# A router on raw rows, with scale and shift of the rows done by GpSimd at the start of the first expert job

## The chip, the core and the metric

One core of a Trainium2 chip runs the whole kernel. The metric is device time in microseconds, the median over executions. TensorE multiplies, VectorE (DVE), ScalarE (ACT) and GpSimd (POOL) work elementwise, SyncE (SP) issues the weight transfers.

## What is computed

The reference is a two-layer encoder for 256 tokens of width 1024, all in float32. Each layer is a mixer (recurrence and attention) and a channel mixer, each with a residual and a layer norm behind it. The channel mixer of layer 0 is dense; that of layer 1 sends each token to two of eight experts. The change is at the two places where a norm meets what follows it in layer 1.

```
for l in range(2):
    mix = hybrid_mixer(x, ...)
    x = layer_norm(ALPHA * x + mix, ln1_g[l], ln1_b[l])
    if l == 0: ffn = (silu(x @ wg) * (x @ wu)) @ wd              
    else:                                                      
        logits = x @ router_w + router_b
        top_logit, top_idx = top_k(logits, 2);  top_w = softmax(top_logit)
        ffn[token] = sum of top_w * expert[top_idx](x[token])
    x = layer_norm(ALPHA * x + ffn, ln2_g[l], ln2_b[l])
```

## The kernel before

**Weights.** All weights stream through SBUF as 319 pieces of 128x2048 float32 (1 MB) into a ring of 11 slots, later 16 and a spare (17). SyncE asks for a piece as soon as the slot's former piece has been used (semaphore `used`, two counts per piece). Products with float32 accuracy are made of three fast products: ScalarE copies a half piece (128x1024) into its rounded high part `whi` (three slots), VectorE subtracts to get the low part `low` (both inputs in SBUF; L1515 in `lo_half`, L1868 in `expert_split`), and TensorE does high x high, high x low, low x high (L639 to L641, L832 to L838 for down projections). A piece is 12 such products.

**Jobs.** The expert phase is eight jobs of 33 pieces, in the order `CLASSES = "WNWNWNWN"`. A wide job (128 rows) splits its pieces as above, a narrow job (64 rows) uses them unsplit (L990, L981). The first wide job always takes expert 7, so that its first 17 pieces can be in the ring before the router has decided; the job order of the other experts comes from GpSimd's tables. In a job the pieces go A0 B0 A1 B1 D0 A2 B2 D1 ...: piece 4 is the first down piece, D0, and every third piece from there is one.

**The router before.** After the last products of mixer 1, `norm(2, ...)` on VectorE takes statistics of each 128-token tile (L1552, L1556) out of PSUM, subtracts the mean and multiplies by the gain (L1562), multiplies by 1/std and adds the shift (L1566) into `x`. TensorE transposes the rows (L623), ScalarE and VectorE copy them out, TensorE makes the logits (L1103). VectorE picks the best two (L1803 to L1817), TensorE counts places by triangular and all-ones matrices (L1119 to L1124), VectorE makes the one-hot rows `S` (L1843), and TensorE gathers the rows of expert 7 with them (`gather_first`, L939). ScalarE and VectorE split the gathered rows (`rows_wide`, L1363 and L1855), and the first expert product follows. `keep_warm` (L633) are filler matmuls between these steps, their numbers in `WARM`.

**GpSimd's tables.** `job_tables` starts when VectorE has written counts and weights (`cnt_rdy`). It is a chain of small instructions on arrays of 8 to 272 columns (L517 to L578), each waiting for the one before. It gives the job order (`order_rdy`, for SyncE), the slots of every job (`tab_rdy` 1; VectorE waits for it at piece 22, `FIRST_S_AT`, where it writes the one-hot rows of the narrow jobs, L1843 and L1845), and the weights (`tab_rdy` 3, needed by the second job).

**Other work in the first wide job.** ScalarE and VectorE split `x` into `xh` and `xl` for the narrow jobs' gathers (`XH_AT`: ScalarE at pieces 5 and 8, VectorE one later); ScalarE wrote the start of the sums, `acc`, just before the job (L1355).

**End of the dense layer.** The last down piece adds both halves of a tile, and only then `y0_ps` (tile 0) or `used` (tile 1) releases VectorE's statistics. The transposes of tile 0 open the next mixer.

Of the kernel before, what the change touches and what calls it, by code (L numbers as in the profile page):

```python
# [18 lines left out]
F32 = mybir.dt.float32  # L19
# [24 lines left out]
NE = 8  # L44
# [48 lines left out]
XH_AT = {5: 0, 8: 1}  # L93
# [31 lines left out]
def place(p):  # L125

    if p < STREAM:
# [4 lines left out]
WARM = {"start": 8, "x1": 5, "mixer": 0, "dense": 0, "last_mixer": 0, "tile": 4, "tile2": 2, "split": 3, "rank": 7,  # L132
        "slots": 3}
# [3 lines left out]

CHANW = TAPS * CT + 4 * CT
# [22 lines left out]
def build(nc, W, x_d, par_d, wbd_d, gb_d, cst_d, rt_d, out_d):  # L161
    with ExitStack() as ctx:
# [42 lines left out]
        rtab = sb("rtab", [P, 3 * P + KT * NE + NE])  # L205
        msc = sb("msc", [P, 272])
# [3 lines left out]
        yh = sb("yh", [P, D], F32R)  # L210
# [6 lines left out]
        tabs = sb("tabs", [P, 688])  # L217
        acc = sb("acc", [P, NT, D])
# [37 lines left out]
        rb = rtab[:, 3 * P + KT * NE:]  # L256
# [20 lines left out]
        def tab(first, n=NE):  # L277
            return tabs[:, first:first + n]

# [41 lines left out]
        x_rdy = sem("x_rdy")  # L321
        xT_ps = sem("xT_ps")
# [23 lines left out]
        y0_ps = sem("y0_ps")  # L346
# [7 lines left out]
        xTb_rdy = sem("xTb_rdy")  # L354
# [22 lines left out]
        tw_e = sem("tw_e")  # L377
        mk_rdy = sem("mk_rdy")
        pos_ps = sem("pos_ps")
        tab_rdy = sem("tab_rdy")  # L380
        order_rdy = sem("order_rdy")
        cnt_rdy = sem("cnt_rdy")
        cnt_ps = sem("cnt_ps")
# [94 lines left out]
        def _(pool):  # L478
# [12 lines left out]
            def job_tables():  # L491
# [86 lines left out]
                G.tensor_copy(jobs_i[:, NJ:], ej[:, NJ:]).then_inc(tab_rdy, 1)  # L578
                by_token(wt[:, :, 1:NTAB + 1], wt_e).then_inc(tab_rdy, 1)

            for l in range(DEPTH):
# [10 lines left out]
                pool.wait_ge(x_rdy, 2 * NT * (2 * l + 1))  # L592
                if l == 0:
                    pool.dma_start(gb.rearrange("p a n -> p (a n)"), gb_d[1]).then_inc(gb_in, 16)
                    low(POOL_PIECES[1])
                else:
                    job_tables()
# [9 lines left out]
        def _(pe):  # L607
# [7 lines left out]
            def transpose_x(ph, t, groups=(0, 1)):  # L615
                for g in groups:
                    if ph == 0:
                        pe.wait_ge(x_in[t], 16)
                        pe.wait_ge(ident_in, 16)
                    else:  # L620
                        pe.wait_ge(x_rdy, 2 * (NT * (ph - 1) + t) + g + 1)
# [21 lines left out]
            def mixer(l):  # L643
# [54 lines left out]
                transpose_x(2 * l, 0)  # L698
                if l == 0:
                    keep_warm(WARM["x1"], 5, quiet)  # L700
# [110 lines left out]
                for t in range(NT):  # L811
                    pe.wait_ge(res_rdy, 4 * l + 2 * t + 2)
                    for j in range(2, 4):
                        pe.wait_ge(yl_rdy, 4 * l + j + 1)
                        down(p0 + 7 + j, heads(j), False, j == 3, t)

            def down(p, act_t, first, last_piece, t):
# [6 lines left out]
                if last_piece and t == 0:  # L824
                    last.then_inc(y0_ps, 1)
# [16 lines left out]
            def gate_up(slot, wlow, half, k, th, tl, t, b):  # L842
# [5 lines left out]
                             wh, wl, kk == 0, kk == KT - 1)  # L848

# [6 lines left out]
            def dense():  # L856
# [29 lines left out]
                for i, (kind, c) in enumerate(FFORDER[:T_MID]):  # L886
                    if i < 2:
                        continue
                    for t in range(NT):
                        if kind == "D":  # L890
                            if t == 0:
                                pe.wait_ge(hTl_rdy, c + 1)
                                if c == 0:
# [3 lines left out]
                                 False, c == NCH - 1, t)  # L897
# [1196 lines left out]
```

## Time and profile before

| | |
|---|---|
| median of 3 runs | 1027.95 us (1027.79 to 1028.08) |
| the profiled execution | 1027.9 us, span 1026.1 us |
| busy, of the span | PE 1005.4, DVE 644.9, ACT 538.7, POOL 86.0 us |
| mean granted TensorE clock | 0.996 |
| last mixer product to first expert product | 352.03 to 366.73 us |
| first wide job | 366.73 to 464.4 us |

Busy PE time counts a pipelined matmul until its modelled end, so a busy PE can still be waiting in part; and fillers count as busy. All times below are microseconds from the span's start.

### The profile page before, as it was taken

The page shows a single profiled execution, that of the slowest core. Times are in us where ns is not written, and L with a number is a line of the kernel's source. Part 1 is how long each engine was busy: PE and PEld are TensorE (multiplying, and loading weights), DVE is VectorE, ACT ScalarE, POOL GpSimd, SP SyncE. Part 2 cuts the span into 40 slices and gives each one's busy share as a digit, 9 for nine tenths or more (in the row PEclk, how much of TensorE's full clock was granted, in tenths as well). Part 3 has the DMA queues.
Part 4 walks back from the last instruction along what each step waited for, and adds up shares of the span by engine and source line. Part 5 has one row for each costly group of instructions (what it writes and reads, how often), then busy time and mean ns, then how long its engine had stood idle before and what let it go on. Part 6 is the DMA issues. An engine that isn't in the chain of part 4 may idle for free.

```text
span 1026.1 us, 15030 instructions
## 1 busy us (share of the span) xinstructions
PE 1005.4 (98%) x5878; PEld 765.8 (75%) x5878; DVE 644.9 (63%) x885; ACT 538.7 (52%) x822; POOL 86.0 (8%) x92
## 2 busy tenths in 40 slices
PE   9999999999999999999999999999999999999995
PEld 7977888888798887886567886558887556888552
DVE  6998554545679889981049993119986117997103
ACT  5786343444459677771147772128775116776112
POOL 0002000000200069910000000000000000000000
PEclk9999999999999999999999999999999999999998
DMA  9945454545584659989999999999999999999993
GB/s 370 383 160 210 174 193 177 201 172 201 219 335 148 232 190 352 370 335 395 421 420 421 421 421 421 419 422 421 420 422 422 419 422 421 419 422 421 420 420 149
DMA packets 48153, 343.23 MB, mean 335 GB/s; under 512 B 5376, under 2 KB 5504, under 8 KB 6864
## 3 DMA queue, kind: packets, MB, share of 16 engines
q1 hardware_dynamic: 46800, 337.14, 82.0%
q0 software_dynamic: 848, 4.51, 1.2%
q8 instruction: 48, 0.79, 0.3%
q10 hardware_dynamic: 432, 0.59, 0.2%
q14 instruction: 25, 0.20, 0.1%
HBM read 341.17 MB, written 1.05 MB: 334 GB/s over the span
## 4 chain that ended last, share of the span: by engine, by line
PE 88%; DVE 7%; ACT 3%; issue 1%; POOL 0%; POOLq 0%; DVEq 0%
PE bank L990 15%; PE bank L639 13%; PE bank L641 13%; PE bank L640 13%; PE bank L981 7%; PE bank L832 7%; PE bank L835 6%; PE bank L838 6%; DVE low L1868 2%; PE bank L853 1%; DVE low L1515 1%; PE bank L1072 1%; PE bank L633 1%; PE bank L623 1%; ACT scr L1281 1%
## 5 line engine op out<-in xcount | busy, mean ns | idle before, releaser
L1868 DVE TENSOR_TENSOR low<-raw,whi 128x1024 fp32r<-128x1024 f32 x246 | 290.6, 1235 | 21.6 <-ACT whi L1385 21.3
L1385 ACT ACTIVATE whi<-raw 128x1024 fp32r<-128x1024 f32 x246 | 242.2, 1051 | 0.3 <-PE bank L641 0.3
L990 PE MATMUL bank<-raw,xg 128*64 128x256 f32 x1312 | 150.1, 380 | 0.0
L1515 DVE TENSOR_TENSOR low<-raw,whi 128x1024 fp32r<-128x1024 f32 x110 | 131.3, 1223 | 25.6 <-ACT whi L1169 24.6
L639 PE MATMUL bank<-whi,xgh 128*128 128x512 f32 x352 | 141.7, 402 | 0.0
L1922 DVE TENSOR_TENSOR he<-he,bank 128x128 f32<-128x128 f32 x44 | 12.7, 289 | 202.5 <-ACT he L1445 202.5
L641 PE MATMUL bank<-whi,xgl 128*128 128x512 f32 x352 | 137.7, 391 | 0.0
L640 PE MATMUL bank<-low,xgh 128*128 128x512 f32 x332 | 129.3, 390 | 0.0
L1169 ACT ACTIVATE whi<-raw 128x1024 fp32r<-128x1024 f32 x114 | 115.8, 1058 | 25.2 <-PE bank L641 17.4
L990 PEld LDWEIGHTS bank<-raw,xg 128*64 128x64 f32 x1312 | 92.1, 137 | 43.2 <-issue 2.4
L639 PE MATMUL bank<-whi,ah 128*128 128x512 f32 (+1 forms) x240 | 92.2, 384 | 3.3 <-DVE al L1527 1.9
L641 PE MATMUL bank<-whi,al 128*128 128x512 f32 (+1 forms) x240 | 90.2, 376 | 0.0
L640 PE MATMUL bank<-low,ah 128*128 128x512 f32 (+1 forms) x240 | 90.0, 375 | 0.0
L981 PE MATMUL bank<-raw,hT 128*64 128x512 f32 x336 | 79.6, 594 | 0.0
L1445 ACT ACTIVATE he<-bank 128x128 f32<-128x128 f32 x44 | 12.2, 278 | 125.0 <-PE bank L990 125.0
L639 PEld LDWEIGHTS bank<-whi,xgh 128*128 128x128 f32 x352 | 66.1, 188 | 15.2 <-DVE low L1868 2.7
L641 PEld LDWEIGHTS bank<-whi,xgl 128*128 128x128 f32 x352 | 66.0, 188 | 14.7
L640 PEld LDWEIGHTS bank<-low,xgh 128*128 128x128 f32 x332 | 62.5, 188 | 11.9
L832 PE MATMUL bank<-whi,hth 128*128 128x512 f32 x224 | 70.2, 394 | 0.3 <-DVE htl L1887 0.3
L838 PE MATMUL bank<-whi,htl 128*128 128x512 f32 x224 | 69.1, 390 | 0.0
L835 PE MATMUL bank<-low,hth 128*128 128x512 f32 x216 | 66.7, 390 | 0.0
L639 PEld LDWEIGHTS bank<-whi,ah 128*128 128x128 f32 x240 | 45.2, 188 | 12.2 <-DVE al L1527 2.4
(310 smaller groups left out, 1376.5 us busy)
## 6 DMA issues: line engine op xcount, KB each, us to landing
raw<-W SPq DMA_DIRECT2D x303, 1024.0 KB, 16.7
spare<-W SPq DMA_DIRECT2D x15, 1024.0 KB, 17.8
scr<-gb_d POOLq DMA_DIRECT2D x3, 1024.0 KB, 5.0
x<-x_d SPq DMA_DIRECT2D x2, 512.0 KB, 5.6
raw<-W SPq DMA_DIRECT2D x2, 512.0 KB, 6.0
scr<-wbd_d POOLq DMA_DIRECT2D x2, 512.0 KB, 9.3
spare<-gb_d SPq DMA_DIRECT2D x1, 1024.0 KB, 14.5
out_d<-acc ACTq DMA_DIRECT2D x2, 256.0 KB, 2.5
```

What stands on the lines that cost most here:

```text
L639: nc.tensor.matmul(out, sh, mh, start=first, stop=False, skip_group_check=True)
L640: nc.tensor.matmul(out, sh, ml, start=False, stop=False, skip_group_check=True)
L641: return nc.tensor.matmul(out, sl, mh, start=False, stop=last, skip_group_check=True)
L832: nc.tensor.matmul(bank[:, 2 + 2 * t + n, :], sh, wh[:, n * 512:(n + 1) * 512], start=st, stop=False, skip_group_check=True)
L835: nc.tensor.matmul(bank[:, 2 + 2 * t + n, :], sh, wl[:, n * 512:(n + 1) * 512], start=False, stop=False, skip_group_check=True)
L838: last = nc.tensor.matmul(bank[:, 2 + 2 * t + n, :], sl, wh[:, n * 512:(n + 1) * 512], start=False, stop=en, skip_group_check=True)
L981: last = nc.tensor.matmul(bank[n * NARROW:(n + 1) * NARROW, 2, :], hT[:, c % 2, h * NARROW:(h + 1) * NARROW], w[:, h * D + n * 512:h * D + ...
L990: last = nc.tensor.matmul(bank[n * NARROW:(n + 1) * NARROW, c % 2, 0:FC].rearrange("p (a n) -> p a n", a=2), xg[:, kk, at:at + NARROW], gu ...
L1169: nc.scalar.activation(whi[:, p % SPLIT, h * HW:(h + 1) * HW], piece_slot(place(p)[0])[:, h * HW:(h + 1) * HW], ACT.Copy).then_inc(hi_rdy, 1)
L1385: nc.scalar.activation(whi[:, q % SPLIT, h * HW:(h + 1) * HW], piece_slot(home(J, i)[0])[:, h * HW:(h + 1) * HW], ACT.Copy).then_inc(hi_rd ...
L1515: V.tensor_tensor(low_of(p)[:, h * HW:(h + 1) * HW], piece_slot(place(p)[0])[:, h * HW:(h + 1) * HW], whi[:, p % SPLIT, h * HW:(h + 1) * H ...
L1868: V.tensor_tensor(low_slot(s)[:, h * HW:(h + 1) * HW], piece_slot(s)[:, h * HW:(h + 1) * HW], whi[:, q % SPLIT, h * HW:(h + 1) * HW].bitca ...
```

## The change

At the end of the dense layer, `down_last` releases each half of a tile by itself (`y_ps`), and the transposes of tile 0 stand between the last products.

In the router the rows are used raw. ScalarE copies the mixer's sums from PSUM into `x` half by half; TensorE transposes and multiplies these raw rows by router weights times gain (`gs`), and VectorE corrects the logits by 1/std, the mean and two column sums. ScalarE then centres and scales the rows in place (`centre`), without gain and shift. The picks and slots are made for each tile by itself, the transposes, logits and counts of tile 0 run between the last products, and the counts go to GpSimd through ScalarE as soon as they are there. The rows gathered for expert 7 get gain and shift after the gather, as per-partition scalars: VectorE for the first four chunks (`first_rows`, semaphore `xv0_rdy`), ScalarE for the other four; ScalarE makes the high parts (`xgh`), VectorE the low ones (`rows_low(0)`, `rows_low(1)`; the prediction calls them low rows 1 and 2). TensorE's first two pieces run all products of a high part first and the low ones behind (`first_products`).

The rows in `x` get gain and shift from GpSimd: four 128x1024 products (`gain_shift`), once the gather has read `x`, ahead of the tables. The weights, `xh`, `xl` and `acc` move to later pieces of the first wide job.

```diff
-XH_AT = {5: 0, 8: 1}
+WEIGHTS_AT = 14
+XH_AT = {7: 0, 13: 1}
+ACC0_AT = {16: 0, 19: 1}
-WARM = {..., "last_mixer": 0, "tile": 4, "tile2": 2, "split": 3, "rank": 7, "slots": 3}
+WARM = {..., "turn": 3, "half": 3, "slots": 1}
...
@@ GpSimd
+                pool.wait_ge(wt_rdy, 1)
                 by_token(wt[:, :, 1:NTAB + 1], wt_e).then_inc(tab_rdy, 1)
+            def gain_shift():
+                pool.wait_ge(gb_in, 16 * 3)
+                pool.wait_ge(xg0_ps, 2)
+                for t in range(NT):
+                    nc.gpsimd.tensor_tensor(x[:, t, :], x[:, t, :], gb[:, 0, :], ALU.mult).then_inc(xg_step, 1)
+                    pool.wait_ge(xg_step, t + 1)
+                    nc.gpsimd.tensor_tensor(x[:, t, :], x[:, t, :], gb[:, 1, :], ALU.add).then_inc(x_rdy, 2)
...
                 else:
+                    gain_shift()
                     job_tables()
@@ TensorE
+            def down_last(p, act_t, t, ph):
+                order = [(0, 0), (0, 1), (1, 0), (1, 1)] if t or ph == 1 else [(0, 0), (1, 0), (0, 1), (1, 1)]
+                for n, k in order:
...
+                    last = downmm(p % SPLIT, low_of(p), k, act_t(t, k), False, k == 1, t, (n,))
+                    if t == NT - 1 and n == 1:
+                        last.then_inc(used, 1)
+                    elif k == 1:
+                        last.then_inc(y_ps, 1)
+                    if t == NT - 1 and ph == 1 and (n, k) in ((0, 1), (1, 0)):
+                        transpose_x(ph + 1, 0, (n,))
+                    elif t == NT - 1 and (n, k) == (0, 1):
+                        logits(0, (0,))
+                        column_sums()
+                    elif t == NT - 1 and (n, k) == (1, 0):
+                        transpose_x(ph + 1, 1, (0,))
+            def first_products(i, slot, wlow):
+                for k in range(4):
...
+                pe.wait_ge(xgl_rdy, i + 1)
+                for k in range(4):
+                    last = nc.tensor.matmul(bank[:, 0, :], xgl[:, 4 * i + k, :], whi[:, slot, k * 512:(k + 1) * 512], ...)
             def router():
+                logits(0, (1,))
+                transpose_x(2 * DEPTH - 1, 1, (1,))
+                keep_warm(WARM["turn"], 2)
+                logits(1, (0,))
+                keep_warm(WARM["half"], 0)
+                logits(1, (1,))
+                nc.tensor.matmul(bank[:, 1, 0:NE], ones, mk[:, 0, :], ...)
+                keep_warm(WARM["slots"], 0)
+                pe.wait_ge(S0_rdy, 1)
+                gather_first(0, 0)
+                pe.wait_ge(mk_rdy, 1)
+                nc.tensor.matmul(bank[:, 1, 0:NE], tri, mk[:, 1, :], ...).then_inc(pos_ps, 1)
+                gather_first(0, 1)
+                counts()
+                pe.wait_ge(S_rdy, 1)
+                gather_first(1, 0)
+                gather_first(1, 1)
@@ ScalarE
+                copy_y(0, 0)
+                copy_y(0, 1)
+                hi_half(p, 0)
+                root(0)
+                copy_xT(0, 0)
+                copy_xT(0, 1)
+                hi_half(p, 1)
+                copy_y(1, 0)
+                centre(0, 0)
+                copy_xT(1, 0)
+                copy_y(1, 1)
+                centre(0, 1)
+                root(1)
+                copy_xT(1, 1)
+                centre(1, 0)
+                centre(1, 1)
@@ VectorE, norm(2) and what follows
+                    sums(0)
+                    stats(0)
+                    lo_half(STREAM, 0)
+                    minus_mean(0)
+                    lo_half(STREAM, 1)
+                    sums(1, (0,))
+                    lo_half(STREAM + 1, 0)
...
+                    offsets(0)
+                    sums(1, (1,))
+                    stats(1)
+                    picks(0)
+                    minus_mean(1)
+                    offsets(1)
+                    places(0)
+                    picks(1)
+                    places(1)
...
+            lo_half(STREAM + 1, 1)
+            dve.wait_ge(xg0_ps, 1)
+            for k in range(4):
+                V.tensor_scalar(first_rows[:, k, :], bank[:, 4, k * P:(k + 1) * P], gainT[:, k:k + 1], shiftT[:, k:k + 1],
+                                ALU.mult, ALU.add).then_inc(xv0_rdy, 1)
+            dve.wait_ge(xv0_rdy, 4)
+            dve.wait_ge(xg0_rdy, 4)
+            rows_low(0)
+            expert_split(0, 2, 0)
+            dve.wait_ge(xgh_rdy, 1)
+            rows_low(1)
+            expert_split(0, 2, 1)
```

## Rows read from the trace of the kernel before

**Rows 1.** Windows: stretch, busy time of each engine (instructions), clock, DMA share, GB/s.
```profile
360.00:369.00 9.00, 9.00 (x61) 7.96 (x61) 6.64 (x26) 4.66 (x7) 2.41 (x8) 1.00 0.00 0
...
375.00:440.00 65.00, 63.91 (x288) 51.73 (x287) 64.02 (x68) 51.02 (x65) 60.33 (x61) 1.00 0.96 360
...
480.00:990.00 510.00, 509.98 (x3054) 359.72 (x3052) 291.14 (x353) 249.05 (x368) 0.00 (x0) 1.00 1.01 421
...
1004.00:1008.00 4.00, 4.00 (x38) 2.43 (x36) 0.00 (x0) 0.28 (x1) 0.00 (x0) 1.00 0.66 279
...
1018.00:1020.00 2.00, 0.00 (x0) 0.00 (x0) 1.91 (x5) 1.96 (x4) 0.00 (x0) 0.50 0.00 0
```

**Rows 2.** Timeline of SyncE's queue: start, length of the group of issues, what.
```profile
369.74 44.59 SPq L446 DMA_DIRECT2D raw<-W  x16
417.67 0.35 SPq L453 DMA_DIRECT2D spare<-W  x1
```

**Rows 3.** Timeline of TensorE, the last expert products.
```profile
1009.58 2.75 PE L981 MATMUL bank<-raw,hT 128*64 128x512 f32 x12
```

**Rows 4.** Timeline of the router: start, length, engine, line, operation, count.
```profile
351.41 0.62 PE L838 MATMUL bank<-whi,al 128*128 128x512 f32 x2
351.87 1.04 PE L623 MATMUL bank<-ident,x 128*128 128x128 f32 x8
...
352.51 1.09 ACT L1197 ACTIVATE xT<-bank 128x512 f32<-128x512 f32 x2 [2.10 <-PE bank L623]
...
353.68 1.84 PE L1103 MATMUL bank<-rtab,xT 128*128 128x8 f32 x16
...
359.70 0.17 DVE L1803 TENSOR_TENSOR msc<-bank,rtab 128x16 f32<-128x16 f32 x1 [0.55 <-PE bank L1103]
...
361.09 0.17 DVE L1817 TENSOR_TENSOR msc<-msc 128x16 f32<-128x16 f32 x1
...
363.15 3.82 PE L939 MATMUL bank<-S,x 128*128 128x128 f32 x32
...
366.73 0.48 PE L639 MATMUL bank<-whi,xgh 128*128 128x512 f32 x1
```

**Rows 5.** Timeline of the dense layer's end, idle time before in brackets.
```profile
269.14 1.29 DVE L1552 BATCH_NORM_STATS2 bnst<-bank 128x6 f32<-128x512 f32 x2 [1.57 <-PE bank L838]
...
276.50 0.50 PE L639 MATMUL bank<-whi,ah 128*128 128x512 f32 x1 [0.97 <-DVE al L1527]
```

**Rows 6.** Timeline of GpSimd and VectorE, mixer 0 to dense layer.
```profile
81.76 5.72 POOL L487 TENSOR_TENSOR low<-raw,whi 128x1024 fp32r<-128x1024 f32 x2 [10.88 <-ACT whi L1169]
83.80 1.45 DVE L1515 TENSOR_TENSOR low<-raw,whi 128x1024 fp32r<-128x1024 f32 x1
```

**Rows 7.** Timeline of TensorE and VectorE in the first wide job.
```profile
378.56 0.70 PE L832 MATMUL bank<-whi,hth 128*128 128x512 f32 x2 [0.32 <-DVE htl L1887]
...
432.10 0.24 DVE L1843 TENSOR_SCALAR S<-rtab,msc 128x64 fp32r<-128x64 f32 x1
...
432.88 2.37 DVE L1868 TENSOR_TENSOR low<-raw,whi 128x1024 fp32r<-128x1024 f32 x2
...
436.38 0.39 PE L639 MATMUL bank<-whi,xgh 128*128 128x512 f32 x1
```

**Rows 8.** Timeline of GpSimd's tables and one VectorE subtraction beside them.
```profile
366.00 0.26 POOL L517 TENSOR_SCALAR tabs<-msc 128x8 f32<-128x8 f32 x1 [27.57 <-DVE msc L1834]
...
368.43 1.10 POOL L515 TENSOR_TENSOR tabs<-tabs 128x8 f32<-128x8 f32 x1
...
423.82 1.83 POOL L568 TENSOR_TENSOR tabs<-tabs,msc 128x272 f32<-128x272 f32 x1
...
424.95 1.79 DVE L1868 TENSOR_TENSOR low<-raw,whi 128x1024 fp32r<-128x1024 f32 x1
...
429.64 1.12 POOL L575 TENSOR_TENSOR msc<-msc,tabs 128x34 f32<-128x34 f32 x1
...
435.27 0.78 POOL L568 TENSOR_TENSOR tabs<-tabs,msc 128x272 f32<-128x272 f32 x1
```

More of the change, by code:

```diff
@@ L129, in place @@
     return home(0, p - STREAM)
-WARM = {"start": 8, "x1": 5, "mixer": 0, "dense": 0, "last_mixer": 0, "tile": 4, "tile2": 2, "split": 3, "rank": 7,
-        "slots": 3}
+WARM = {"start": 8, "x1": 5, "mixer": 0, "dense": 0, "turn": 3,
+        "half": 3, "slots": 1}
 POOL_PIECES = (MIXP + 1, MIXP + FFP + 1)
+RTW = 3 * P + KT * NE + NE + 2 * KT
 CHANW = TAPS * CT + 4 * CT
@@ new lines, in logits @@
+            def logits(t, groups):
+                for g in groups:
+                    pe.wait_ge(xTa_rdy, 2 * t + g + 1)
+                    for k in range(4 * g, 4 * g + 4):
+                        last = nc.tensor.matmul(bank[:, 3 - t, (3 + t) * NE:(4 + t) * NE], xT[:, k, t * P:(t + 1) * P],
+                                                gs[:, 0, k, :], start=k == 0, stop=k == KT - 1, skip_group_check=True)
+                        if t and k == 5:
+                            pe.wait_ge(mk0_rdy, 1)
+                            nc.tensor.matmul(bank[:, 3, 0:NE], tri, mk[:, 0, :], start=True, stop=True,
+                                             skip_group_check=True).then_inc(pos0_ps, 1)
+                if groups[-1] == 1:
+                    last.then_inc(lg_ps, 1)
@@ L1037, in wide_job @@
                     wl = low_slot(home(J, i)[0])
+                    if first and i < 2:
+                        first_products(i, slot, wl)
+                        continue
                     for h in range(2):
@@ L1095, in router @@
             def router():
-                def logits(t):
-                    for g in range(2):
-                        if t == 1 and g == 1:
-                            pe.wait_ge(xTb_rdy, 1)
-                        else:
-                            pe.wait_ge(xTa_rdy, 2 * t + g + 1)
-                        for k in range(4 * g, 4 * g + 4):
-                            last = nc.tensor.matmul(bank[:, 3, (3 + t) * NE:(4 + t) * NE], xT[:, k, t * P:(t + 1) * P],
-                                                    rw[:, k * NE:(k + 1) * NE], start=k == 0, stop=k == KT - 1)
-                    last.then_inc(lg_ps, 1)
@@ L1426, in wide_job @@
                     for h in range(2):
-                        if i + 2 < FFP:
+                        if i + 2 < FFP and not (first and i == 0):
                             expert_split(J, n, i + 2, h)
```

307 lines of the change are left out of this document (198 added, 109 removed).

## The prediction

> **What bounds the kernel now.** I read the windows view first, then the queue's issues, then the timeline around the router, and last what VectorE and GpSimd do in the first wide job. Three regimes show. From 480 on the DMA engines move 421 GB/s, the same rate through wide and narrow jobs; before that, from 375 to 440, they move 360 [rows 1]. The lower rate is TensorE's pace: the ring was full when the router began, nothing moved between 360 and 369 [rows 1], and the next piece was asked for at 369.74, when the first expert piece was half used up [rows 2]. So each microsecond by which the first wide job starts or ends earlier or later moves the weight stream with it, and the end. A second witness: the stream dies away during 1004 to 1008 [rows 1] while TensorE's last product group runs from 1009.6 [rows 3], so the stream has only some 2 us to spare, too little to swallow a shift. I therefore count everything at one place, the end of the first wide job, and carry the sum to the end unchanged.
>
> The router is a chain, not a load: TensorE's last real product of the mixer ends at 352.03, its first expert product starts at 366.73 [rows 4]; the matmuls between are mostly fillers. In the first wide job VectorE is busy 64.0 of 65 us and GpSimd 60.3 [rows 1], so this job has almost no spare VectorE time. That is where the change puts four large GpSimd products.
>
> **Part 1, end of the dense layer.** VectorE's statistics of tile 0 start at 269.14, after both halves; TensorE stands idle 0.97 us before 276.50 because the split of the transposed rows is late [rows 5]. Now each half is released by itself (half a piece, 6 products of 0.23 us or 1.4 us, less one statistics instruction of 0.65 us), so the rows are ready 0.65 us earlier, and their 8 transposes (1.04 us, [rows 4]) run between the last products instead of behind them. First group of transposes at 273.1, high part 0.55 us, low part 0.65 us: ready at 274.9, before TensorE is free at 275.5. The wait of 0.97 goes: **-1.0 us**. At the least 0.5 (if one link is late), at the most 1.0, since the wait is all there is.
>
> **Part 2, the router.** Prices [rows 4, 5]: copy of half a tile 0.55, statistics of half 0.65, 128x8 matmul 0.115, gather matmul 0.12 (8 per tile and half, 0.95), transposes of half a tile 0.5; the six picking steps from logits to mask take 359.70 to 361.26, and for one tile I take 1.25. On TensorE the transposes of tile 0, four logits, the column sums and half of tile 1's transposes now stand between the last products: 1.0 + 0.9 + 0.25 + 0.5, so the last product ends at 354.9 instead of 352.0. From there: copy 355.5, statistics and variance 356.45; VectorE picks tile 0 until 357.75, makes the second mean term and offsets until 358.35. TensorE meanwhile does the rest of the logits with 6 fillers (0.23 each) and the first count, done 359.3. Slots of tile 0 at 359.85, picks of tile 1 at 361.1. TensorE: gather of tile 0 from 360.1, the second count when the mask is there (361.2), gather, counts, gather of tile 1: it ends at 364.7. VectorE's halves of pieces 0 and 1 (1.2 each) fill its waits; the last of them ends at 363.4, before the gathered rows are there. Scale and shift go on in four VectorE and four ScalarE steps of 128 columns, which no row shows; 0.24 us for 64 columns [rows 7] and 0.55 for 512 bound them, I take 0.25. The first is there at 364.1, so the first product starts at about 364.75. **-2.0 us** against 366.73; bounds 0 (a link of 0.2 late at each of ten steps) and -3.5 (no filler on the path).
>
> **Part 3, the four products and the port.** What GpSimd costs VectorE stands in two places. GpSimd's two 128x1024 products span 81.76 to 87.48; a VectorE subtraction issued between them at 83.80 took 1.45 us [rows 6] where it takes about 1.2 alone (two in 2.37, [rows 7]): it waited for the first to end, then ran 1.1 while the second waited, and 5.72 - 1.1 leaves 2.3 for each product. In the tables the same at small scale: a GpSimd instruction that takes 0.78 alone took 1.83, and the subtraction behind it 1.79 [rows 8]. So two instructions with both inputs in SBUF take turns, each for its whole length, and a large product costs VectorE 2.25 us. The Trainium skill says the same of a long product (SBUF — State Buffer, section Who interferes with whom: a VectorE instruction with two SBUF inputs and a GpSimd instruction that reads SBUF exclude each other for the whole instruction). By it the time is the sum below; if the products were free for VectorE, it would be that of the second rival.
>
> The products wait for the last gather (364.8), the moment at which VectorE must make low parts. Taking turns: product 1 until 367.15, low rows 1 (0.55) until 367.7, product 2 until 369.95, first half of piece 2 (1.1) until 371.05, product 3 until 373.3, low rows 2 until 373.85, product 4 until 376.1, second half of piece 2 until 377.2, then piece 3, the hidden rows and piece 4 until 382.8. TensorE: 8 products until 366.55, waits 1.2 for low rows 1; then 12 products until 370.4, waits 3.4 for low rows 2; and so on. The first down piece (piece 4), which starts at 378.56 now [rows 7], starts at 382.85: **+4.3 us**, that is -2.0 from the router and **+6.3 from the port**. Bounds of the 6.3: 0 if VectorE loses nothing, 9.0 if all four holds (4 x 2.25) reach TensorE. I take the ledger, since its two row prices are direct.
>
> **Part 4, the tables come later.** The tables' 65 instructions up to the slots of the narrow jobs run from 366.00 to 430.76: seven free ones until 368.43, then 58 at 1.07 us, each behind a subtraction [rows 8]. VectorE needs them at 432.10 [rows 7]: a margin of 1.3. In the new order they start at 376.1, and their first seven meet the same crowd (7 x 1.07 = 7.5 in place of 2.4). Undisturbed they would end at 376.1 + 7.5 + 62.3 = 445.9. VectorE arrives at 432.10 + 4.3 = 436.4, 9.5 us or 8.9 instructions short; while it stands, GpSimd is free: 8.9 x 0.35 (the price of the first seven) and 0.4 for a larger one (0.78): ready at 439.9, a wait of 3.5. VectorE's lead hides part: its first half of piece 24 is ready at 434.07 and TensorE needs it at 436.38 [rows 7], 2.3. So **+1.2 us** on TensorE (0 to 3.5). The order of the jobs, which the queue needs for its 34th piece (asked for at 417.67, [rows 2]), is ready twenty instructions into the tables, near 398: hidden.
>
> **What moves without a price.** The high and low parts of the rows for the narrow jobs (two ScalarE copies, two VectorE subtractions of 1.2) move from pieces 5 to 9 to pieces 7 to 20; the weights' seven small steps leave the router's end for piece 14; the start of the sums (two ScalarE copies of 1 us) goes to pieces 16 and 19. VectorE's amount in this job hardly changes, and I leave its loss there as it is. If they hide behind the lead of 2.3, up to 2.4 us (2 x 1.2) comes back. No transfer is added. The longer table load (16 columns more) is in long before.
>
> **Sum.** -1.0 -2.0 +6.3 +1.2 = +4.5 us. The profiled execution took 1027.9 (its span of 1026.1 and 1.8 around it), the median of the runs shown is 1027.95: 1032.4 us. 0.2% is 2 us, about what a measurement of this kernel can tell from no change: 1025.9 to 1030.0 counts as the same.
>
> **Rivals.** *The clock falls as well.* TensorE's wait of 3.4 us for low rows 2 is longer than its wait of 0.97 [rows 5], through which the clock stayed at 1.00, 2.4 GHz; after its last work at the end the grant goes to 0.50, 1.2 GHz [rows 1]. A product then takes 0.45 instead of 0.23; of the 24 products in the next stretch (5.4 us more) over half hides behind the late low parts: +2 us, 1034.5. For it: the wait is there by my ledger. Against it: single fillers could fall into it, and no row shows the bound. The Trainium skill (TensorE: Matmul & The Clock Gate, section HAM oscillation — how this bites in real kernels) has waits of this kind lower the clock; the time by that rule is this rival's. Chance 0.14.
>
> *Faster: the products cost VectorE nothing*, because they find the port free, between or beside its instructions. Place: 364.9 to 376. Then piece 4 starts 2.1 earlier than now, the tables start at 374.5, and their wait costs TensorE 0 to 1.1: -1.0 - 2.1 + 0 to 1.1, 1024.8 to 1025.9, about 1025.4. It decides when port and tables together cost under 3.0; I count 7.5. For it: GpSimd's first product finds VectorE waiting for ScalarE. Against it: both rows of part 3. Chance 0.18.
>
> *Same: the late extras pay back.* The port costs its 6.3, but VectorE, no longer loaded at pieces 5 to 9, regains the 2.4 and the tables arrive in time: -3.0 + 6.3 - 2.4 = +0.9, 1028.8. Against it: the tables' margin of 1.3 is gone with the first product. Chance 0.16.
>
> **How the numbers follow.** Likeliest (chance 0.52): 1032.4, by itself 1030.3 to 1035. With the clock rival, slower has 0.66; same 0.16; faster 0.18. The range for 8 in 10 reaches down to the faster rival's middle and up between the clock's case and the port's bound of 9.0: 1025.4 to 1036.
>
> **What would show it.** Part 1: no idle time before the first products of the second mixer. Part 2: counted from the dense layer's end, the first expert product comes some 2 us earlier than now. Part 3: four GpSimd instructions of 2.3 to 3.4 us at the start of the job, subtractions of up to 3.4 us between them, two TensorE waits of 1 and 3 us. Part 4: VectorE idle before its rows of slots, GpSimd's instructions there at 0.3. Wrong if subtractions beside the products keep 1.2 us, or if VectorE doesn't wait at the slots.

## The result, and the profile after

The changed kernel took 1032.8 us (median of 4, 1032.6 to 1033.1) against 1028.0 before: ratio 1.0047, 95% interval 1.0035 to 1.0058. The profiled execution has a span of 1031.1, 5.0 more than before. The prediction (1032.4, range 1025.4 to 1036, slower with 0.66) was right in size and sign, though one of its terms measured nothing and another, left at nothing, took its place.

The timeline of the end of the dense layer, after (start, length, engine, line, what; idle time before in brackets):

```profile
272.81 0.60 PE L659 MATMUL bank<-ident,x 128*128 128x128 f32 x4
...
274.07 0.69 DVE L1682 TENSOR_TENSOR al<-bank,ah 128x512 fp32r<-128x512 f32 x1 [0.89 <-ACT ah L1275]
...
275.08 0.39 PE L675 MATMUL bank<-whi,ah 128*128 128x512 f32 x1
```

The second mixer's first product starts at 275.08 without idle time, in place of 276.50 with 0.97 [rows 5]: 1.42 us gained. Not all of it arises here. TensorE's last down piece of the dense layer starts 0.27 earlier already, before, then after:

```profile
266.19 0.62 PE L832 MATMUL bank<-whi,hth 128*128 128x512 f32 x2
```

```profile
265.92 0.39 PE L893 MATMUL bank<-whi,hth 128*128 128x512 f32 x1
```

From there to the second mixer's first product it is 9.16 in place of 10.31: 1.15 at the place of the change. The 0.27 ahead of it is not explained; the kernel before has one trace, and its spread is not known.

The timeline from the router's end to the first down piece, after:

```profile
363.14 0.47 PE L920 MATMUL bank<-whi,xgh 128*128 128x512 f32 x1
363.26 2.38 POOL L610 TENSOR_TENSOR x<-x,scr 128x1024 f32<-128x1024 f32 x1 [25.97 <-PE bank L1020]
...
364.06 2.12 DVE L2044 TENSOR_TENSOR xgl<-xr,xgh 128x512 fp32r<-128x512 f32 x1 [0.45 <-ACT xgh L1500]
...
365.78 2.67 POOL L612 TENSOR_TENSOR x<-x,scr 128x1024 f32<-128x1024 f32 x1
...
366.11 3.42 DVE L2063 TENSOR_TENSOR low<-raw,whi 128x1024 fp32r<-128x1024 f32 x1
366.24 1.20 PE L926 MATMUL bank<-whi,xgl 128*128 128x512 f32 x4 [1.02 <-DVE xgl L2044]
...
368.41 3.32 POOL L610 TENSOR_TENSOR x<-x,scr 128x1024 f32<-128x1024 f32 x1
...
369.45 2.82 DVE L2044 TENSOR_TENSOR xgl<-xr,xgh 128x512 fp32r<-128x512 f32 x1
...
371.87 2.64 POOL L612 TENSOR_TENSOR x<-x,scr 128x1024 f32<-128x1024 f32 x1
...
372.33 1.94 PE L926 MATMUL bank<-whi,xgl 128*128 128x512 f32 x4 [3.08 <-DVE xgl L2044]
...
374.60 1.10 POOL L540 TENSOR_SCALAR tabs<-msc 128x8 f32<-128x8 f32 x1
...
381.08 0.70 PE L893 MATMUL bank<-whi,hth 128*128 128x512 f32 x2 [0.25 <-DVE htl L2082]
```

The first expert product starts at 363.14 (366.73 before, [rows 4]): 3.59 earlier, of which the router has 2.17. Then GpSimd's four products and VectorE's instructions end one behind the other like cars at a one-lane bridge: 365.64, 366.18, 368.45, 369.53, 371.73, 372.27, 374.51 (the first, third, fifth and last are GpSimd's). TensorE waits 1.02 and 3.08 us for low rows, and the first down piece, D0, starts at 381.08 in place of 378.56 [rows 7]. The port, as the prediction calls these turns, so took 2.52 + 3.59 = 6.11 us. The Trainium skill's rule on the two engines (SBUF — State Buffer, section Who interferes with whom: one holds the shared read for its whole instruction, the other waits) fits: VectorE's half of piece 2 took 3.42 where it takes 1.22 alone.

The rest of the job, by the starts of the down pieces in TensorE's timeline (D4 is the fifth, D7 the eighth; the last mark is the first product of the narrow job behind it), with the experiments that are told below:

| kernel | D0 | D0 to D4 | D4 to D7 | D7 to narrow job | narrow job starts | median |
|---|---|---|---|---|---|---|
| before | 378.56 | 35.24 | 25.30 | 25.34 | 464.44 | 1028.0 |
| after | 381.08 | 34.05 | 28.57 | 26.13 | 469.83 | 1032.8 |
| e1_tiny | 374.70 | 34.02 | 28.58 | 25.99 | 463.29 | 1026.5 |
| e9_half | 376.77 | 33.97 | 28.57 | 26.13 | 465.44 | 1028.7 |
| e2_held | 381.92 | 35.67 | 28.63 | 26.03 | 472.25 | 1035.4 |
| e3_fillers | 381.03 | 34.20 | 28.62 | 26.02 | 469.87 | 1033.1 |
| e5_weights | 382.33 | 34.03 | 27.33 | 26.01 | 469.70 | 1031.5 |
| e4_early | 381.13 | 34.67 | 27.40 | 26.86 | 470.06 | 1033.2 |
| e8_late | 381.04 | 34.04 | 28.18 | 26.64 | 469.90 | 1033.0 |
| e6_vector | 376.10 | 35.81 | 28.85 | 25.42 | 466.18 | 1029.4 |
| e7_vector | 375.28 | 35.35 | 25.62 | 26.39 | 462.64 | 1025.7 |

So behind D0 the change loses 2.87 us more: -1.19, +3.27, +0.79. The prediction had nothing there, and had 1.2 us for tables that come too late. Those came in time: the timeline of GpSimd and VectorE, after:

```profile
407.65 0.20 POOL L571 TENSOR_SCALAR tabs<-tabs 128x8 f32<-128x8 f32 x1
...
409.21 2.46 DVE L2063 TENSOR_TENSOR low<-raw,whi 128x1024 fp32r<-128x1024 f32 x2 [1.39 <-ACT whi L1537]
...
435.36 1.12 POOL L598 TENSOR_TENSOR msc<-msc,tabs 128x34 f32<-128x34 f32 x1
...
437.82 0.24 DVE L2033 TENSOR_SCALAR S<-rtab,msc 128x64 fp32r<-128x64 f32 x1
```

The tables up to the slots end at 436.48, VectorE reaches its rows of slots at 437.82 and does not wait. They took 61.9 us from 374.60, where the prediction counted 69.8: the first seven took 6.5 (counted 7.5), the rest 55.4 (counted 62.3), 0.97 each in place of 1.07. Where VectorE stands idle, as for ScalarE before 409.21, four of them pass in the time of one; why each took less on the whole than in the kernel before is not shown.

From the narrow job on, TensorE's pace does not change: the job starts 5.39 later, and the last product group starts 5.40 later (the first row here; [rows 3] before). In the window of the first wide job, the first one below, the stream moves 346 GB/s in place of 360; the later windows are as before but for the stream's end, shifted with the rest (columns as in [rows 1]; the timeline of TensorE, then the windows, after):

```profile
1014.98 2.74 PE L1087 MATMUL bank<-raw,hT 128*64 128x512 f32 x12
```

```profile
375.00:440.00 65.00, 62.16 (x277) 49.92 (x276) 62.58 (x73) 51.22 (x65) 59.57 (x70) 0.99 0.93 346
480.00:990.00 510.00, 509.99 (x3054) 359.70 (x3052) 291.85 (x354) 248.94 (x368) 0.00 (x0) 1.00 1.01 421
1004.00:1008.00 4.00, 4.00 (x38) 2.43 (x36) 0.00 (x0) 0.28 (x1) 0.00 (x0) 1.00 1.02 416
```

Behind the start of the last product group the span ends after 16.13 us in place of 16.49. The 0.36 were not forecast, and no run explains them.

The theory that went into the experiments: two amounts of VectorE's time make the loss, the turns that it gives to GpSimd's products up to D0, and small work moved to places where VectorE no longer has a lead. The rivals: the clock, the place of the products, ScalarE or the tables for the later part.

### The profile page after: what moved, and what is told of

Its sections match the earlier page's. It is cut to its first block, busy times and chain, and to the rows that moved or that the text cites. A ratio compares the mean times of both kernels' runs of the same rounds, so it can differ in the third digit from the quotient of the medians.

```text
span 1031.1 us, 15049 instructions
## 1 busy us (share of the span) xinstructions
PE 1004.9 (97%) x5868; PEld 765.0 (74%) x5868; DVE 650.9 (63%) x893; ACT 546.3 (53%) x839; POOL 94.1 (9%) x96
## 3 DMA queue, kind: packets, MB, share of 16 engines
HBM read 341.18 MB, written 1.05 MB: 332 GB/s over the span
## 4 chain that ended last, share of the span: by engine, by line
PE 85%; DVE 11%; ACT 3%; issue 1%; POOL 0%; POOLq 0%; DVEq 0%
PE bank L1096 15%; PE bank L675 12%; PE bank L677 12%; PE bank L676 12%; PE bank L1087 7%; PE bank L893 6%; PE bank L899 6%; PE bank L896 6%; DVE low L2063 4%; PE bank L934 1%; DVE low L1670 1%; PE bank L1181 1%; PE bank L659 1%; PE bank L669 1%; ACT scr L1413 1%
## 5 line engine op out<-in xcount | busy, mean ns | idle before, releaser
L2063 DVE TENSOR_TENSOR low<-raw,whi 128x1024 fp32r<-128x1024 f32 x246 | 294.8, 1253 | 22.7 <-ACT whi L1537 22.4
L1670 DVE TENSOR_TENSOR low<-raw,whi 128x1024 fp32r<-128x1024 f32 x110 | 131.4, 1223 | 25.7 <-ACT whi L1264 24.7
L675 PE MATMUL bank<-whi,xgh 128*128 128x512 f32 x344 | 138.9, 404 | 0.0
L677 PE MATMUL bank<-whi,xgl 128*128 128x512 f32 x344 | 134.9, 392 | 0.0
L676 PE MATMUL bank<-low,xgh 128*128 128x512 f32 x324 | 126.7, 391 | 0.0
L637 POOL TENSOR_TENSOR acc<-acc,spare 128x512 f32<-128x512 f32 x2 | 2.5, 1265 | 579.7 <-ACT acc L1651 579.7
```

The source lines that it names most:

```text
L675: nc.tensor.matmul(out, sh, mh, start=first, stop=False, skip_group_check=True)
L676: nc.tensor.matmul(out, sh, ml, start=False, stop=False, skip_group_check=True)
L677: return nc.tensor.matmul(out, sl, mh, start=False, stop=last, skip_group_check=True)
L1670: V.tensor_tensor(low_of(p)[:, h * HW:(h + 1) * HW], piece_slot(place(p)[0])[:, h * HW:(h + 1) * HW], whi[:, p % SPLIT, h * HW:(h + 1) * H ...
L2063: V.tensor_tensor(low_slot(s)[:, h * HW:(h + 1) * HW], piece_slot(s)[:, h * HW:(h + 1) * HW], whi[:, q % SPLIT, h * HW:(h + 1) * HW].bitca ...
```

## The experiments

**e1_tiny: nearly no products.** The addition of the shift is cut in the same way.

```diff
-  nc.gpsimd.tensor_tensor(x[:, t, :], x[:, t, :], gb[:, 0, :], ALU.mult)
+  nc.gpsimd.tensor_tensor(x[:, t, 0:8], x[:, t, 0:8], gb[:, 0, 0:8], ALU.mult)
```

> GpSimd's four products cover 8 columns of x in place of 1024, at the same place and with the same signals; scale and shift of the remaining columns of x are left out. Theory (the products cost VectorE turns, 6.1 us up to the first down piece): the waits of 1.2 and 1.9 us for the low rows go, the first down piece starts near 375.0 in place of 381.1, and since GpSimd's tables also end earlier, part of the later loss (4.1 us between the fourth and the last down piece) goes too: 1026.7 if all the later loss stays, 1024 if half of it goes. Rival 1 (the first wide job is late because work was moved inside it and the products cost little): at most 2 us less, 1031. Rival 2 (the weight stream does not follow TensorE down): 1030, with TensorE waiting for weights.

1026.5 us (0.9989, 0.998 to 0.9998), 6.3 under the changed kernel. D0 comes 6.38 earlier, and every stretch behind it is the same to 0.14 us. So the products cost what the ledger said, and the later loss is none of theirs; nor does it come from the tables, which start 10 us earlier here. VectorE's timeline in this kernel also shows what it could give away for nothing, its waits for ScalarE:

```profile
365.84 0.69 DVE L2044 TENSOR_TENSOR xgl<-xr,xgh 128x512 fp32r<-128x512 f32 x1 [0.16 <-ACT xgh L1505]
366.79 1.23 DVE L2063 TENSOR_TENSOR low<-raw,whi 128x1024 fp32r<-128x1024 f32 x1 [0.26 <-ACT whi L1264]
369.26 1.23 DVE L2063 TENSOR_TENSOR low<-raw,whi 128x1024 fp32r<-128x1024 f32 x1 [1.24 <-ACT whi L1537]
```

Four VectorE instructions beside the products took 7.9 us longer than here (2.12, 3.42, 2.82 and 3.40 in place of 0.69, 1.22, 0.69 and 1.23); waits of 0.16, 0.26 and 1.24 that stand here are gone there. 7.9 - 1.7 = 6.2, which is the price at D0 (6.38) but for 0.2.

**e9_half: the products of one tile.** Again the addition likewise.

```diff
+  w = (D, 8)[t]
-  nc.gpsimd.tensor_tensor(x[:, t, :], x[:, t, :], gb[:, 0, :], ALU.mult)
+  nc.gpsimd.tensor_tensor(x[:, t, 0:w], x[:, t, 0:w], gb[:, 0, 0:w], ALU.mult)
```

> GpSimd's products on the first tile stay at 1024 columns, those on the second cover 8 columns; scale and shift of the rest of the second tile are left out. All four cost 6.4 us at the first down piece. Theory (each product takes one turn of VectorE, and all turns weigh alike): half is left, first down piece at 377.9, 1029.7. Rival 1 (the first turns fall where VectorE waits for ScalarE anyway, so the last two carry nearly all of the price): first down piece at 375.5 to 376.5, 1027 to 1028.5. Rival 2 (the first two carry it): 380, 1032.

1028.7 us (1.0009, 1.0 to 1.0018), D0 at 376.77: between the two expectations. The first pair costs 2.07 and the second 4.31. In the changed kernel VectorE's four instructions are longer than in e1_tiny by 1.43, 2.20, 2.13 and 2.17. The first is shorter, since GpSimd had begun 0.80 us ahead of VectorE; and the first pair uses up the 1.7 us in which VectorE would have waited. 3.63 - 1.66 leaves 1.97 for the first pair, and the second pays its 4.30 in full.

**e2_held: the products wait for the low rows.**

```diff
   pool.wait_ge(xg0_ps, 2)
+  pool.wait_ge(xgl_rdy, 2)
```

> GpSimd's first product waits until the second half of the low rows is made, nothing else changes. Theory (what counts is the sum of turns that VectorE gives up before the first down piece, not where they fall): TensorE's waits of 1.2 and 1.9 us for the low rows go and the clock stays at 1.00, but VectorE makes up for it at pieces 2 to 4; the first down piece stays within 0.8 us of 381.1, the tables start 4 us later: 1032 to 1034. Rival (the place counts: behind the low rows VectorE has a lead that hides the turns): the first down piece comes 2 to 4 us earlier, 1029 to 1031.

1035.4 us (1.0074, 1.006 to 1.0087). D0 comes 0.84 later, at the edge of the theory's 0.8, and the rival is out; but the clock did not stay at 1.00, and the time is 1.4 above the theory's bound. TensorE now waits 2.0 us (before 374.05) and 2.65 us further on, and the clock falls behind both. Timeline of TensorE and windows of this kernel (the last three columns are granted clock, DMA share, GB/s):

```profile
381.92 1.19 PE L894 MATMUL bank<-whi,hth 128*128 128x512 f32 x2 [2.65 <-DVE htl L2083]
```

```profile
380.00:382.00 2.00, 0.08 (x1) 0.12 (x1) 2.00 (x4) 1.58 (x2) 1.75 (x4) 0.93 0.80 238
382.00:384.00 2.00, 2.00 (x5) 1.61 (x6) 2.00 (x2) 0.00 (x0) 1.91 (x2) 0.50 0.68 287
384.00:386.00 2.00, 2.00 (x7) 1.55 (x7) 2.00 (x4) 0.00 (x0) 1.84 (x3) 0.71 0.00 0
```

D0's products run at 1.2 GHz, and the step from D0 to D1 takes 10.04 in place of 8.55: 1.5 us that no late low part hides.

**e3_fillers: the clock in the changed kernel.** There too it fell, behind the wait of 3.08. Windows of the changed kernel, then of this one:

```profile
372.00:374.00 2.00, 1.67 (x4) 1.36 (x5) 2.00 (x2) 0.00 (x0) 2.00 (x1) 0.63 0.05 20
374.00:376.00 2.00, 2.00 (x6) 1.54 (x5) 2.00 (x2) 1.69 (x3) 1.83 (x3) 0.52 0.28 53
```

```profile
372.00:374.00 2.00, 1.74 (x8) 1.44 (x9) 2.00 (x2) 0.50 (x2) 2.00 (x1) 1.00 0.03 12
374.00:376.00 2.00, 1.23 (x6) 0.72 (x5) 2.00 (x2) 2.00 (x3) 1.83 (x3) 1.00 0.80 201
```

```diff
+  keep_warm((5, 9)[i], 6)
   pe.wait_ge(xgl_rdy, i + 1)
```

> Before TensorE's two waits for the low rows stand 5 and 9 filler products into a bank that nothing reads. Theory (VectorE's chain sets the first down piece, the clock's fall to 0.5 from 372.5 to 375.9 hides behind it): clock at 1.00 throughout, first down piece within 0.4 us of 381.1, 1032.4 to 1033.2. Rival (the clock's fall costs its 2 us): first down piece at 379, 1031.

1033.1 us (1.0052, 1.0039 to 1.0066), D0 at 381.03. The clock holds at 1.00, and nothing is won: products that are done sooner wait for VectorE's second half of piece 2 instead, here in TensorE's timeline of this kernel:

```profile
375.60 0.50 PE L675 MATMUL bank<-whi,xgh 128*128 128x512 f32 x1 [0.77 <-DVE low L2064]
```

The clock rival's event took place, its 2 us did not.

**e5_weights: the weights' seven steps from piece 14 to piece 25.**

```diff
-WEIGHTS_AT = 14
+WEIGHTS_AT = 25
```

> Only the seven steps of the weights move, from piece 14 to piece 25, where VectorE waits for ScalarE. Theory (VectorE is the bound at piece 14): the step between down pieces of 9.75 us goes to 8.4 and the time to 1031.5. Rival (they hide beside GpSimd's tables, and the long step is the work of ScalarE): the step stays, 1032.8; or the last table waits for the weights and the start of the second job is late by as much, 1032.8 too.

1031.5 us (1.0035, 1.0021 to 1.0048): 1.3 gained, as the theory had it, and the step from D4 to D5 is 8.43 in place of 9.75. TensorE's D4 and D5 and the wait of VectorE that the seven steps fill at their new place, in the changed kernel; then D4 and D5 in this one, where that wait is gone:

```profile
415.13 0.69 PE L893 MATMUL bank<-whi,hth 128*128 128x512 f32 x2
...
424.88 0.62 PE L893 MATMUL bank<-whi,hth 128*128 128x512 f32 x2
...
451.01 4.63 DVE L2063 TENSOR_TENSOR low<-raw,whi 128x1024 fp32r<-128x1024 f32 x4 [1.37 <-ACT whi L1537]
```

```profile
416.36 0.61 PE L893 MATMUL bank<-whi,hth 128*128 128x512 f32 x2
...
424.79 0.62 PE L893 MATMUL bank<-whi,hth 128*128 128x512 f32 x2
```

(The profiled execution has D0 late by 1.25 for a reason told in the last section; its later stretches are comparable.)

**e4_early and e8_late: the place of the low parts of x.** First e4_early, then e8_late.

```diff
-XH_AT = {7: 0, 13: 1}
-ACC0_AT = {16: 0, 19: 1}
+XH_AT = {5: 0, 8: 1}
+ACC0_AT = {6: 0, 9: 1}
```

```diff
-ACC0_AT = {16: 0, 19: 1}
+ACC0_AT = {21: 0, 22: 1}
```

> High parts, copies and low parts of x go back to the pieces of the kernel before (high parts at pieces 5 and 8, copies 6 and 9, low parts 7 and 10). Theory (VectorE has no lead left behind GpSimd's products and works at TensorE's pace, so an extra of 1.2 us costs about 1 us wherever it stands): the steps between down pieces of 9.4 near 425 and 434 go back to 8.4, those near 390 and 398 grow to 9.4, the time stays at 1032.3 to 1033.3. Rival (the late place is what costs, beside the tables and the copies on ScalarE): the extras cost as before, 0.7 each, and the step of 11.0 is 10.2 again: 1031 to 1031.5.

> Only the copies of x into the sums, and with them VectorE's two low parts of x, move from pieces 16 and 19 (17 and 20 for VectorE) to 21 and 22 (22 and 23). Theory (VectorE bound up to the gather of the narrow job's rows behind the eighth down piece): the steps of 9.4 near 425 and 434 go to 8.4, but the same 2.4 us stand ahead of the gather and of the next low parts: the step of 11.0 grows to 12 or 13; 1032 to 1033. Rival (TensorE's own gather of 1.9 us hides them): 1030.8.

1033.2 (1.0053, 1.0039 to 1.0067) and 1033.0 us (1.0049, 1.0035 to 1.0063): at neither place is the time shorter. The steps that hold the low parts were D1 to D3 before (9.12 and 9.17, where others have 8.43) and are D5 to D7 in the changed kernel (9.42 and 9.41; D5 is the 424.88 above). Before, then the changed kernel:

```profile
387.08 0.62 PE L832 MATMUL bank<-whi,hth 128*128 128x512 f32 x2
...
396.20 0.62 PE L832 MATMUL bank<-whi,hth 128*128 128x512 f32 x2
...
405.37 0.61 PE L832 MATMUL bank<-whi,hth 128*128 128x512 f32 x2
```

```profile
434.30 0.61 PE L893 MATMUL bank<-whi,hth 128*128 128x512 f32 x2
...
443.70 0.62 PE L893 MATMUL bank<-whi,hth 128*128 128x512 f32 x2
```

For e8_late the theory holds. The step from D5 is 8.43, those from D6 and D7 are 9.99 and 11.53 in place of 9.41 and 11.01: VectorE hands the delay on until TensorE has to wait for it, and no wait is filled (the 1.37 before 451.01 stands on). Its rival, hidden low parts, falls.

In e4_early the sum is the theory's, but the reason is another. Up to D5 the two low parts cost 0.83 (D0 to D4 34.67 in place of 34.05, D4 to D5 9.96 in place of 9.75) where they cost 0.99 + 0.98 in the changed kernel, and VectorE comes to its rows of slots 2.2 us sooner. There it waits for GpSimd's tables, and TensorE then for VectorE. Timeline of VectorE and TensorE in e4_early:

```profile
437.97 0.38 DVE L2033 TENSOR_SCALAR S<-rtab,msc 128x64 fp32r<-128x64 f32 x1 [2.34 <-POOL msc L598]
...
447.40 0.44 PE L934 MATMUL bank<-ident,he 128*128 128x128 f32 x2 [1.11 <-DVE he L2078]
```

The steps from D6 and D7 are 9.01 and 11.74, 2.1 us more in sum than in the kernel before. So the rival of e4_early, a dear late place, is not refuted: the tables took back what the early place gave, and no run has early low parts and early tables together. The copies on ScalarE moved with the low parts; no run moves them alone.

**e6_vector: VectorE makes the products.** GpSimd goes straight to its tables; VectorE makes one product at each of its steps in `SCALE_AT` (the expectation calls them pieces; the low parts made in step i are those of piece i + 2, so step 1, below, is ahead of piece 3's).

```diff
+SCALE_AT = {2: (0, 0), 4: (0, 1), 7: (1, 0), 10: (1, 1)}
...
-                    gain_shift()
                     job_tables()
...
+            def gain_shift(t, a):
...
+                op, sem_, by = ((ALU.mult, xg_step, 1), (ALU.add, x_rdy, 2))[a]
+                V.tensor_tensor(x[:, t, :], x[:, t, :], gb[:, a, :], op).then_inc(sem_, by)
```

> VectorE makes the same four 128x1024 products itself, one each ahead of pieces 2, 4, 7 and 10, and GpSimd starts its tables at once. Theory (a product on GpSimd takes 2.25 us of VectorE's time, on VectorE 1.2, and the tables come 11 us earlier): the early waits go, each step between down pieces that holds a product is 0.7 to 1.2 us longer: 4 x 0.7 to 4 x 1.2 in place of 6.1, 1029.5 to 1031.5, less what the earlier tables give back (up to 2). Rival (VectorE is the bound and the tables' small instructions take turns with it as before): 1032 to 1033, no gain.

1029.4 us (1.0018, 1.0009 to 1.0027), 3.5 under the changed kernel. Against e1_tiny the four products now cost 2.8 us in place of 6.3: they take 1.21 to 1.35 us each on VectorE, where a product on GpSimd made a VectorE instruction 1.43 to 2.20 us longer. The tables start 13 us earlier here, which by e1_tiny is not what helped. The rival, no gain, falls.

**e7_vector: each thing at its cheapest place.** On top of e6_vector:

```diff
-WEIGHTS_AT = 14
-ACC0_AT = {16: 0, 19: 1}
+WEIGHTS_AT = 25
+ACC0_AT = {21: 0, 22: 1}
+SCALE_AT = {1: (0, 0), 4: (0, 1), 7: (1, 0), 10: (1, 1)}
```

> VectorE makes the four products as in the kernel with products ahead of pieces 2, 4, 7 and 10, but the first one stands ahead of piece 3 (where VectorE waited 1.24 us for ScalarE), the weights stand at piece 25 and the low parts of x at pieces 22 and 23. Theory (each extra is worth what it costs at its place): 1029.35 less 1.2 for the first product, less 1.3 for the weights, less 0 to 1 for the low parts: 1026 to 1027, under the kernel before. Rival (amount of VectorE's work sets the end of the first wide job, not the place): 1028.5 to 1029.4.

1025.7 us (0.9979, 0.997 to 0.9988): 3.6 under e6_vector, 7.1 under the changed kernel and 2.2 under the one before, a little under the theory's 1026 to 1027. So the dense end's and the router's gains are there to be had. Timeline of VectorE and TensorE in e6_vector, then in e7_vector:

```profile
369.31 1.23 DVE L2067 TENSOR_TENSOR low<-raw,whi 128x1024 fp32r<-128x1024 f32 x1 [1.24 <-ACT whi L1532]
...
376.10 0.70 PE L888 MATMUL bank<-whi,hth 128*128 128x512 f32 x2 [1.37 <-DVE htl L2086]
```

```profile
368.05 1.22 DVE L2045 TENSOR_TENSOR x<-x,scr 128x1024 f32<-128x1024 f32 x1
369.38 1.25 DVE L2067 TENSOR_TENSOR low<-raw,whi 128x1024 fp32r<-128x1024 f32 x1
...
375.28 0.70 PE L888 MATMUL bank<-whi,hth 128*128 128x512 f32 x2 [0.48 <-DVE htl L2086]
```

The first product fills the wait of 1.24 for ScalarE, and D0 gains 0.82. From D4 to D7 the stretch is 25.62, nearly the 25.30 of before. Three things move at once here; no run moves them one by one from e6_vector.

**e10_behind: the dense end's transposes back behind the last products.**

```diff
+                transpose_x(2 * l, 0)
                 if l == 0:
-                    transpose_x(0, 0)
...
-                    if t == NT - 1 and ph == 1 and (n, k) in ((0, 1), (1, 0)):
-                        transpose_x(ph + 1, 0, (n,))
```

> In the dense layer's end the transposes of the first tile's rows go back behind the last products, to the start of the second mixer; the halves are still released one by one. Theory (with the rows ready 0.65 us earlier, but 8 transposes of 1.04 us behind the last product, TensorE waits again for the split): 1.0 to 1.4 us longer, 1033.8 to 1034.2. Rival 1 (the gain came from the early halves alone): 0.3 longer at most, 1033.1. Rival 2 (the shift does not reach the end): 1032.8.

The wait of before is back. Timeline of TensorE in this kernel:

```profile
265.75 0.39 PE L891 MATMUL bank<-whi,hth 128*128 128x512 f32 x1
...
274.00 1.03 PE L659 MATMUL bank<-ident,x 128*128 128x128 f32 x8
276.01 0.50 PE L675 MATMUL bank<-whi,ah 128*128 128x512 f32 x1 [0.98 <-DVE al L1680]
```

The first product comes 0.93 later than in the changed kernel. Counted from the start of the last down piece it is 10.26 here, 9.16 in the changed kernel and 10.31 before: the place of the transposes is worth 1.10 us, the early halves by themselves 0.05. By the mixer's last product 0.33 of the 1.10 is made good (77.59 us from the first product to it in place of 77.92), so some 0.8 should reach the end. The median, 1035.1 (1.0062, 1.0048 to 1.0076), is 1.5 above that; the five times are 1033.6, 1033.9, 1035.1, 1035.2 and 1035.2. The two low ones lie 0.75 and 1.05 above the changed kernel, near the theory's 1.0 and above both rivals; the rest is the matter of the last section and of the last run.

**e11_warm: more fillers in the router of e10_behind.**

```diff
-        "half": 3, "slots": 1}
+        "half": 5, "slots": 3}
```

> The kernel with the transposes behind the last products, whose five times fell into two groups (1033.6 and 1033.9, and three at 1035.1 to 1035.2; in the profiled one the clock was 0.50 from 359 to 362 in the router), with four fillers more there: 5 in place of 3 between the second tile's logits, 3 in place of 1 before the wait for the slots. Theory (the router's small products don't hold the clock by themselves, the fillers do): the clock stays at 1.00 in the router and all executions lie within 0.5 us of each other, between 1033.6 (the fillers fall into waits) and 1034.6 (four times 0.23 on the path). Rival (the fall has nothing to do with fillers): two groups 1.3 us apart as before.

1034.6 us (1.0068, 1.0054 to 1.0081): 1034.3, 1034.3, 1034.6, 1035.0 and 1036.1. Not settled: four are near each other, but one lies 1.5 above the median, and five executions don't tell one in five from three in five. The profiled execution, 1034.3, keeps the clock at 1.00. The four fillers cost 0.7 us by the lower times, and by the trace: from the mixer's last product to the first expert product it is 10.83 us, in the changed kernel 10.15.

## Why the prediction was right, step by step

- *Part 1*, -1.0 predicted, -1.42 measured, of which 0.27 was there ahead of the change. The 1.15 that is left is a little over the "at the most 1.0", which took the wait for all there is. The wait went because the transposes stand between the last products: with them behind, e10_behind waits 0.98 again, although the halves are released early there too.
- *Part 2*, -2.0 predicted, -2.17 measured. The chain held link by link: with the 1.42 added back, the first gather starts at 359.87 (360.1 forecast), the second tile's picks end at 360.85 (361.1), the last gather ends at 364.52 (364.7). No run takes the router's steps apart.
- *Part 3*, +6.3 predicted, 6.11 measured between the traces and 6.38 by e1_tiny. The order of turns in the ledger is that of the timeline, and the waits of 1.02 and 3.08 are its 1.2 and 3.4. This rules out the rival in which the products cost VectorE nothing. (That rival asked for less than the prediction says: to come out under its 1025.9, port and tables together had to cost under 1.0, not under 3.0.) e2_held and e9_half show that the turns are an amount, less what VectorE would have waited.
- *The clock rival*: its fall happened (0.63 and 0.52 behind the wait of 3.08) and cost nothing that can be measured (e3_fillers). It costs where no late low part covers it (e2_held).
- *Part 4*, +1.2 predicted, 0 measured. VectorE doesn't wait at the slots, which the prediction itself named as a sign of being wrong. The step that failed is "Undisturbed they would end at 376.1 + 7.5 + 62.3" (445.9): they ended at 436.48. They started 1.5 earlier, the first seven took 1.0 less, and the rest 6.9 less, because the price of 1.07 from the kernel before did not hold (0.97). VectorE came at 437.82, so the margin of 1.3 us was there again. The wait itself is no fiction: where VectorE comes to the slots sooner against the tables, it stands there 2.34 us (e4_early) and 0.59 us (e5_weights).
- *What moves without a price*, 0 predicted, +2.87 measured. The step that failed is "VectorE's amount in this job hardly changes, and I leave its loss there as it is". Two things are wrong in it. The weights are new in this job: 1.3 us (e5_weights). And the low parts of x cost 1.43 us before (steps of 9.12 and 9.17 where others have 8.43), while VectorE still had a lead; behind the port it has none, and they cost 0.99 + 0.98, 0.54 more. A later place doesn't help (e8_late); at the early one they cost 0.83, and what that gave was lost at the tables (e4_early). Of the 1.0 left, 0.79 stand behind D7 and 0.20 between D2 and D3. Behind D7 TensorE waits 0.50 for VectorE where it waited for nothing before, so a lead that is gone is the likely cause; it is not shown, since no run leaves the low parts out, and in e6_vector, which has them at the same pieces, that stretch takes 25.42, as before.
- *The sum*, +4.5 predicted: -1.42 - 2.17 + 6.11 + 2.87 = +5.39, carried unchanged from the narrow job's first product to the last products (+5.40), as the first part of the prediction has it; the end is 0.36 shorter, so the span grew by 5.0, and the median by 4.8.

Of the wrong zero's 2.87, 2.0 were taken back by the superfluous 1.2 and by 0.4 + 0.2 + 0.2 in the first three parts, and 0.36 by the shorter end, which nobody had forecast. The time was right for its main reason, the port, and partly by luck for the rest.

## What to carry to other kernels

Handing elementwise work to an idle engine is no gift when the two take turns at SBUF: here a product cost VectorE up to 2.2 us on GpSimd and 1.2 on VectorE itself. When an engine works at the pace of the bound one, ask of each piece of work only two things: is it new in this stretch, and is there a wait that it can fill (here 1.24 us for ScalarE, and the 1.37 that took in the weights); moving it to a place without a wait bought nothing (e8_late). Then look for the wait that binds next: in e4_early VectorE gained 2.2 us and spent them waiting for the tables. And a price read from the trace of before may hold only while the engine's lead does: the same low parts cost 0.69 and 0.74 with a lead and 0.99 and 0.98 without.

## What the runs showed of the hardware that was not expected

In the router the clock can fall while the profile shows TensorE busy throughout (a matmul counts as busy until its modelled end). Windows of the profiled execution of e5_weights:

```profile
356.00:358.00 2.00, 2.00 (x17) 1.86 (x16) 1.14 (x8) 1.57 (x3) 0.00 (x0) 1.00 1.02 430
358.00:360.00 2.00, 2.00 (x12) 1.99 (x12) 1.28 (x9) 1.99 (x3) 0.00 (x0) 0.58 0.89 377
360.00:362.00 2.00, 2.00 (x13) 2.00 (x12) 1.45 (x4) 0.59 (x2) 0.00 (x0) 0.57 0.00 0
```

Before the fall TensorE did the logits' 128x8 products, transposes and a few fillers, busy 2.00 of 2.00; the gather products then ran at 1.2 GHz, and the first expert product came at 364.37, 1.23 later than in the changed kernel, whose same instructions kept 1.00. The profiled execution of e10_behind shows the same from 359 to 362. In both it is 11.52 us from the mixer's last product to the first expert product; in the nine other profiles of this router it is 10.13 to 10.15. The times of the kernels with this router scatter accordingly: 14 of their 83 (e11_warm's five included) lie 1 to 1.6 us above their kernel's lower group, while the 64 times of the kernel before, whose router has 19 fillers where this one has 7, all lie within 0.6 us. The two profiled executions with the fall are of upper times, the others of lower ones; and in e1_tiny, e3_fillers, e6_vector and e9_half the eight upper times have the lowest mean clock of their kernel, in e4_early and e10_behind they don't. So the fall makes at least the two times that have a profile; what sets it off stays open (e11_warm did not settle it).
